# A Trainium2 encoder block: the mixer stage laid out anew, with the state-space group beside the k, v, q projections and its half of the output product beside attention

**Trace summary.** The page is one execution under the profiler, slowest core; times in us unless marked ns, Lnnn a source line. Parts: engine busy times, 40 slices in busy tenths (PEclk is TensorE's granted clock), DMA queues, the critical chain, the costliest instruction groups (busy, mean ns, idle before and its releaser), DMA issues.

```text
span 1660.2 us, 22264 instructions
## 1 busy us (share of the span) xinstructions
PE 1619.3 (98%) x7680; PEld 1332.2 (80%) x7680; DVE 1096.7 (66%) x1711; ACT 720.3 (43%) x1317; POOL 535.9 (32%) x953
## 2 busy tenths in 40 slices
PE   7999999999999999999997999999999999999997
PEld 5778888888888888787876788788888888888886
DVE  5866667766678888426575556866666566577765
ACT  6544443433434445336635434533333344344442
POOL 4004788778767876200053341000000000000011
PEclk8999999999999999999998999999999999999999
DMA  6345334433597544622463143233333333885443
GB/s 212 125 102 106 114 116 142 155 118 114 197 328 218 163 109 121 218 86 89 111 150 141 42 133 130 89 102 102 101 107 130 119 102 100 282 301 148 122 112 122
DMA packets 158537, 231.65 MB, mean 140 GB/s; under 512 B 18785, under 2 KB 97249, under 8 KB 154849
## 3 DMA queue, kind: packets, MB, share of 16 engines
q1 hardware_dynamic: 155360, 222.66, 41.8%
q0 software_dynamic: 3072, 7.62, 2.4%
HBM read 156.09 MB, written 74.15 MB: 139 GB/s over the span
## 4 chain that ended last, share of the span: by engine, by line
PE 88%; DVE 6%; ACT 1%; issue 1%; DMA 1%; POOL 1%; SPq 0%; POOLq 0%; DVEq 0%; ACTq 0%
PE bank L1148 28%; PE bank L1150 27%; PE bank L1149 27%; DVE hblo L2257 1%; PE bank L1515 1%; DVE ws_lo L2221 1%; PE bank L1457 1%; PE bank L1479 1%; PE bank L1502 0%; PE bank L1492 0%; DVE htmp L2168 0%; DVE d_lo L2391 0%; PE bank L1172 0%; PE bank L1435 0%; PE bank L1409 0%
## 5 line engine op out<-in xcount | busy, mean ns | idle before, releaser
L1148 PE MATMUL bank<-hbhi,ws_lo 128*128 128x512 f32 x1056 | 414.1, 392 | 9.2 <-DVE ws_lo L2221 4.9
L1150 PE MATMUL bank<-hbhi,ws_hi 128*128 128x512 f32 x1056 | 411.7, 390 | 0.0
L1149 PE MATMUL bank<-hblo,ws_hi 128*128 128x512 f32 x1056 | 411.7, 390 | 0.0
L2821 POOL TENSOR_TENSOR ssq<-ssq,sqt 128x512 f32<-128x512 f32 x25 | 38.0, 1518 | 673.3 <-ACT sqt L1665 672.0
L1148 PEld LDWEIGHTS bank<-hbhi,ws_lo 128*128 128x128 f32 x1056 | 198.7, 188 | 56.2 <-issue 7.0
L1148 PE MATMUL bank<-d_hi,ws_lo 128*128 128x512 f32 x616 | 240.6, 391 | 0.0
L1150 PE MATMUL bank<-d_hi,ws_hi 128*128 128x512 f32 x616 | 239.8, 389 | 0.0
L1149 PE MATMUL bank<-d_lo,ws_hi 128*128 128x512 f32 x616 | 239.7, 389 | 0.0
L1150 PEld LDWEIGHTS bank<-hbhi,ws_hi 128*128 128x128 f32 x1056 | 198.7, 188 | 41.9
L1149 PEld LDWEIGHTS bank<-hblo,ws_hi 128*128 128x128 f32 x1056 | 198.8, 188 | 41.1 <-issue 0.5
L1733 ACT ACTIVATE loc<-bank 128x512 f32<-128x512 f32 x160 | 95.6, 597 | 254.9 <-PE bank L1150 254.9
(11 more groups left out here) (304 smaller groups left out, 2623.6 us busy)
## 6 DMA issues: line engine op xcount, KB each, us to landing
b_scratch<-loc SPq DMA_DIRECT2D x42, 1024.0 KB, 7.4
d_in<-b_scratch SPq DMA_DIRECT2D x154, 256.0 KB, 3.3
raw2a<-in_ff_w_up_dram SPq DMA_DIRECT2D x44, 512.0 KB, 4.8
loc<-in_ff_w_gate_dram SPq DMA_DIRECT2D x36, 512.0 KB, 4.7
x_scratch<-xT SPq DMA_DIRECT2D x6, 2048.0 KB, 10.8
dw_lo_place<-in_ff_w_down_dram SPq DMA_DIRECT2D x8, 1024.0 KB, 8.0
xT<-x_scratch SPq DMA_DIRECT2D x8, 1024.0 KB, 6.6
x_in<-in_x_dram SPq DMA_DIRECT2D x8, 512.0 KB, 6.7
```

The source lines that it names most:

```text
L1148: nc.tensor.matmul(o, wl, rh, start=first, stop=False, skip_group_check=chain)
L1149: nc.tensor.matmul(o, wh, rl, start=False, stop=False, skip_group_check=chain)
L1150: return nc.tensor.matmul(o, wh, rh, start=False, stop=last, skip_group_check=chain)
L2821: pool.tensor_tensor(ssq_of(norm, h), ssq_of(norm, h), sqt_of(norm, a), ALU.add).then_inc(ssq_done, 1)
```

**Old kernel.**

- time of three executions: 1662.38 us median (1659.94 to 1662.72)
- span of the profiled execution, first to last instruction (the record has no separate time for it): 1660.2 us
- TensorE busy with matmuls: 1619.3 us, 98% of the span
- VectorE, ScalarE, GpSimd busy: 1096.7, 720.3, 535.9 us
- chain that ended last: PE 88%, DVE 6%, ACT 1%, others under 1% each or 1%
- mean granted TensorE clock: 0.990

**Reference program.**

```python
D_MODEL, SEQ, CHUNK, D_ATTN, D_SSM, HEAD_DIM, D_FF = 1024, 1024, 64, 512, 512, 64, 2816
N_Q_HEADS, N_KV_HEADS, N_SSM_GROUPS, SSM_GROUP_CH, SSM_STATE = 8, 2, 32, 16, 64
...
x = x + 0.5 * swiglu(rms_norm(x, ff1_norm), ff1_w_gate, ff1_w_up, ff1_w_down)
h = rms_norm(x, mix_norm)
proj = h @ w_in                       # q 512, k 128, v 128, u 512 columns
attn = banded_sink_attention(q, k, v, sink)   # each chunk of 64 rows sees itself and the chunk before
ssm = s5_ssm_glu(u, ...)              # below
mixed = concatenate([rms_norm(attn, attn_out_norm), rms_norm(ssm, ssm_out_norm)], axis=-1)
x = x + mixed @ w_out
x = x + 0.5 * swiglu(rms_norm(x, ff2_norm), ff2_w_gate, ff2_w_up, ff2_w_down)
return rms_norm(x, final_norm)
...
def s5_ssm_glu(u, ...):               # 32 groups of 16 channels, 64 complex states each
    states = scan over rows of  s = lam_bar * s + b_bar @ u
    y = real(c @ states) + d_skip * u
    z = gelu(y)
    return z * sigmoid(z @ w_glu + b_glu)
```

**Change tried.** The order of work in the mixer is new; the arithmetic is the same. The projection goes u, k, v, first half of q; the state-space steps E, K, I, Y lie between its half units, then come the gate product and the second half of q (its upper four input tiles, the norm of the state-space group, then its lower four). The output product is cut in two: the state-space half is 16 pieces (`ssm_piece`, p0 to p15) put between the attention steps, each added to x by VectorE as it is done, and the attention half (`att_part`) is 16 pieces behind the attention norm, added likewise, so VectorE makes 32 additions to x where it made 16. `fill` is gone. Buffers are placed anew in SBUF; u is stored with its channels in another order, so that each quarter comes back by one transfer and not by eight; the steps K to Y and the transposed v windows take the four banks 4 to 7 in turn. Cut to its core:

```diff
-IN_WHAT = [("k", 0), ("v", 0)] + [("q", i) for i in range(4)] + [("u", i) for i in range(4)]
...
+IN_WHAT = {0: ("u", 0), 1: ("u", 1), 2: ("u", 2), 3: ("u", 3), U_K: ("k", 0), U_V: ("v", 0),
+           U_QA: ("q", 0), U_QA + 1: ("q", 1), U_QB: ("q", 2), U_QB + 1: ("q", 3)}
...
-N_FF1, N_MIX, N_ATT, N_SSM, N_FF2, N_END = range(6)
...
+N_FF1, N_MIX, N_SSM, N_ATT, N_FF2, N_END = range(6)
...
-WITH_PE = {(6, 0): steps("v0 v1"), (7, 0): steps("v2 v3"), (10, 0): steps("E0 E1 E2"), (11, 0): steps("E3 E4 E5"),
-           (12, 0): steps("E6 E7 S0"), (13, 0): steps("S1"), (14, 0): steps("S2"), (14, 1): steps("T0"),
-           (15, 0): steps("T1 S3"), (15, 1): steps("V0"), (16, 0): steps("S4 T2"), (16, 1): steps("V1"),
-           (17, 0): steps("S5 T3 V2"), (17, 1): steps("S6"), (18, 0): steps("T4 V3"), (18, 1): steps("S7 V4 T5"),
-           (19, 1): steps("V5 T6")}
-WITH_ACT = {9: steps("e0 e1 e2"), 10: steps("e3 e4 e5"), 11: steps("e6 e7 X0"), 12: steps("X1"), 13: steps("C0 X2 C1 O0"),
-            14: steps("X3"), 15: steps("C2 O1 X4"), 16: steps("C3 O2 X5"), 17: steps("C4 O3 X6 O4"),
-            18: steps("C5 X7 O5 C6")}
-WITH_DVE = steps("A0 w8 A1 B0 B1 A2 w9 A3 B2 A4 B3 A5 B4 W0 A6 B5 A7 B6 B7")
-MIXER_PE = steps("K0 K1 V6 K2 K3 I0 T7 I1 V7 I2 f0 I3 f1 Y0 f2 Y1 f3 Y2 f4 Y3")
-MIXER_ACT = steps("k0 k1 k2 k3 O6 k4 k5 k6 k7 C7 O7 W1 s0 s1 s2 s3 s4 s5 s6 s7 y0 y1 g0 W2 y2 g1 y3 g2 g3")
-MIXER_DVE = steps("d0 d1 d2 d3 d4 d5 d6 d7 R0 W1 R1 R2 R3 b3 a0 a1 z0 z1 W2 z2 z3")
...
-FILL, N_FILL_ATT = (20, 24, 8, 12, 6), 2
...
+IN_ORDER = [(0, 0), (1, 0), (2, 0), (0, 1), (1, 1), (2, 1)] + [(u, h) for u in range(3, U_GLU) for h in range(2)]
+N_FIRST = len(IN_ORDER)
+IN_ORDER += [(u, h) for u in (U_QB, U_QB + 1) for h in range(2)]
+END_IN = {u: IN_ORDER.index((u, 1)) + 1 for u in IN_WHAT}
+IN_BANK = [1, 3, 5] + [(o + 1) % 2 for o in range(3, N_FIRST)] + [2, 3, 1, 0]
+WITH_PE = {(4, 0): steps("E0 E1 E2 E3"), (5, 0): steps("E4 E5 E6 E7"), (6, 0): steps("K0"), (6, 1): steps("I0"),
+           (7, 0): steps("I1 K1"), (7, 1): steps("I2"), (8, 0): steps("K2"), (8, 1): steps("K3"), (9, 0): steps("I3"),
+           (9, 1): steps("Y0"), (10, 1): steps("Y1"), (11, 1): steps("Y2"), (12, 0): steps("Y3"),
+           (13, 1): steps("v0 v1 v2 v3")}
...
+MIXER_DVE = steps("W3 D0 W4 d0 d1 W5 R0 R1 d2 d3 R2 W6 d4 d5 d6 d7 R3 b3 W7 W8 v0 v1 v2 v3 z0 z1 W9 z2 z3 W10")
...
+GATED_ACT = ([("G", 0), ("G", 1), ("S", 0), ("G", 2), ("S", 1), ("G", 3), ("S", 2), ("W", 11), ("G", 4), ("S", 3)]
+             + [("G", 5), ("S", 4), ("G", 6), ("S", 5), ("G", 7), ("S", 6), ("S", 7), ("W", 12), ("R", 0), ("R", 1)])
+GATED_DVE = [("G", 0), ("G", 1), ("G", 2), ("G", 3), ("W", 11), ("G", 4), ("G", 5), ("G", 6), ("G", 7), ("W", 12), ("R", 0), ("R", 1)]
...
+ATT_PE = steps("S0 p0 S1 p1 S2 p2 T0 p3 V0 S3 T1 p4 V1 S4 T2 p5 V2 S5 T3 p6 V3 S6 T4 p7 V4 S7 T5 p8 V5 T6 p9 V6 p10 T7 p11 V7"
+               " p12 p13 n0 n1 p14 r0 p15")
+ATT_ACT = steps("X0 X1 C0 W13 X2 O0 W14 C1 X3 O1 C2 X4 O2 W15 C3 X5 O3 C4 X6 O4 s0 s1 C5 X7 O5 s2 s3 C6 O6 W16 C7 O7 s4 s5 s6 s7 W17 n0 n1 h0 h1 h2 h3 W18 h4 h5 h6 h7 W19")
+ATT_DVE = steps("A0 p0 A1 B0 p1 p2 A2 W13 B1 p3 W14 A3 B2 p4 A4 B3 W15 p5 A5 B4 p6 A6 B5 p7 A7 B6 p8 a0 B7 p9 p10 W16 p11"
+                " a1 p12 W17 p13 n0 p14 h0 h1 h2 h3 p15 W18 n1 h4 h5 h6 h7 W19")
...
-EARLY_BANKS, LATE_BANKS = [5, 6, 7], [6, 7, 5, 0, 1, 6, 7, 5, 0, 1, 6, 7, 5, 0, 1, 6, 7, 4, 5, 0, 1, 6, 7, 4]
...
 def bank_of(n):
-    return EARLY_BANKS[n % 3] if n < N_EARLY else LATE_BANKS[n - N_EARLY]
+    return 4 + n % 4
...
-GLU_BANK = [0, 1, 2, 5]
...
-OUT_ORDER = [(n, 0) for n in range(3)] + [(n, 1) for n in range(3)] + [(n, h) for h in range(2) for n in range(3, KD)]
-OUT_BANK = [0, 1, 2, 4, 5, 6]
...
+GLU_BANK = [4, 5, 6, 7]
...
+OUT_ORDER = [(n, h) for h in range(2) for n in range(KD)]
+ATT_BANK = [0, 1, 2, 4, 5, 6]
+SSM_BANK = [6, 7, 5]
...
+        ffn_loads(0, first_in)
+        sp.wait_ge(down_taken, 28)
+        sp.dma_start(xs_d[:, :, hs(0)], xT[:, :, hs(0)]).then_inc(x_parked, 16)
+        sp.dma_start(xs_d[:, 4:8, hs(1)], xT[:, 4:8, hs(1)]).then_inc(x_parked, 16)
+        load_in(2)
+        sp.wait_ge(down_out, 28)
+        sp.wait_ge(eb_stored, 4 * 32 + 16)
+        sp.dma_start(ebs[:, :, :, :], eb_d).then_inc(eb_loaded, 16)
         for i in range(2):
-            sp.dma_start(xT[:, 4 * i:4 * i + 4, :], xs_d[:, 4 * i:4 * i + 4, :]).then_inc(x_parked, 16)
-        for n in range(2, N_OUT):
-            load_out_unit(n)
+            sp.wait_ge(cl_stored[i], 16 * (NJ // 2))
+        sp.dma_start(CL[:, :, :, :], cl_d).then_inc(cl_loaded, 16)
+        load_in(3)
+        sp.wait_ge(down_taken, 32)
+        sp.dma_start(xs_d[:, 0:4, hs(1)], xT[:, 0:4, hs(1)]).then_inc(x_parked, 16)
+        load_in(4)
+        store_u(0)
+        load_csn(0)
+        load_u8(0)
+        load_in(5)
+        store_u(1)
+        load_csn(1)
+        load_u8(1)
+        store_u(2)
+        load_csn(2)
+        load_u8(2)
+        load_csn(3)
+        store_k(0)
+        load_in(6)
+        load_m(0)
+        store_k(1)
+        load_in(7)
+        load_m(1)
+        store_u(3)
+        load_u8(3)
+        store_k(2)
+        load_m(2)
+        load_glu(0)
+        store_k(3)
+        sp.wait_ge(k_stored, 64)
+        sp.dma_start(biast[:, :, :], bias_c).then_inc(bias_loaded, 16)
+        load_m(3)
+        store_y(0)
+        load_y(0)
+        load_glu(1)
+        store_y(1)
+        load_y(1)
+        store_y(2)
+        load_y(2)
+        store_y(3)
+        load_y(3)
+        load_in(U_QB)
+        load_in(U_QB + 1)
+        load_out_unit(U_SSM)
+        load_out_unit(U_SSM + 1)
+        sp.wait_ge(glu_out, 8)
+        for i in range(4):
...
-        def fill(i):
-            if i < N_FILL_ATT:
-                pe.wait_ge(o_taken, 8)
-            else:
-                pe.wait_ge(y_taken, 2)
-            for n in range(FILL[i]):
-                nc.tensor.matmul(bank[4][:, 0:P], ident[:, :], ident[:, :], start=True, stop=True)
+        def ssm_piece(i):
+            n, h = i // 2, i % 2
+            u = U_SSM + n // 2
+            hi, lo = w_split(u)
+            pe.wait_ge(w_lo_done, u + 1)
+            if i >= 3:
+                pe.wait_ge(mix_taken, i - 2)
+            elif i == 2:
+                pe.wait_ge(h_tmp, split_before(N_ATT))
+            else:
+                pe.wait_ge(glu_tanh, 8)
+            for k in range(4):
+                if i == 0:
+                    wait_lo(pe, split_before(N_SSM) + 2 * (k + 1))
+                c = slice(k * 256 + n % 2 * P, k * 256 + n % 2 * P + P)
+                last = mm3(bank[SSM_BANK[i % 3]][:, :], hi[:, c], lo[:, c], hT_hi[:, 4 + k, hs(h)], hT_lo[:, 4 + k, hs(h)],
+                           k == 0, k == 3, True)
+            last.then_inc(mix_out, 1)
         step = {"K": blocks_k, "E": transposes_e, "I": inject, "Y": outputs_y,
-                "S": scores, "T": transposes_p, "V": weighted, "v": windows_v, "f": fill}
-        seen = set()
-        for o, (n, h) in enumerate(IN_ORDER):
...
+        for o in range(N_FIRST):
+            u, h = IN_ORDER[o]
...
+            if o < 3:
+                pe.wait_ge(down_taken, takes(0, N_PROD - 1))
+            elif o == 3:
+                pe.wait_ge(down_taken, takes(0, N_PROD - 1) + 1)
+            elif o == 4:
+                pe.wait_ge(proj_taken, 1)
+            else:
+                pe.wait_ge(proj_taken, o - 1)
+            tiles = {0: split_before(N_MIX), 3: split_before(N_MIX) + KD}.get(o)
+            project(u, h, bank[IN_BANK[o]][:, :], range(KD), True, True, tiles,
+                    lambda: [step[kind](b) for kind, b in WITH_PE.get((o, 1), ())]).then_inc(proj_out, 1)
             second_half(N_MIX)(o)
...
+        for o in range(N_FIRST, len(IN_ORDER)):
+            u, h = IN_ORDER[o]
+            if o < N_FIRST + 2:
+                pe.wait_ge(scanned, 32)
+            else:
+                pe.wait_ge(proj_taken, o - 3)
+            last = project(u, h, bank[IN_BANK[o]][:, :], range(4, KD), True, False)
+            if o == N_FIRST + 1:
                 norm_sum(N_SSM, 0)
                 norm_sum(N_SSM, 1)
+        last.then_inc(proj_high, 1)
+        norm_spread(N_SSM, 0)
+        norm_spread(N_SSM, 1)
+        for o in range(N_FIRST, len(IN_ORDER)):
+            u, h = IN_ORDER[o]
+            project(u, h, bank[IN_BANK[o]][:, :], range(4), False, True).then_inc(proj_out, 1)
+        for kind, b in ATT_PE:
+            step[kind](b)
+        def att_part(i, ks):
+            n, h = OUT_ORDER[i]
...
+            elif i == 3:
+                pe.wait_ge(o_taken, 8)
+            elif i < 6:
+                pe.wait_ge(mix_taken, N_SSM_OUT - 5 + i)
+            else:
+                pe.wait_ge(mix_taken, N_SSM_OUT + i - 5)
+            for k in ks:
+                if n < 3:
+                    wait_lo(pe, split_before(N_ATT) + 4 * h + k + 1)
+                c = slice(k * 256 + n % 2 * P, k * 256 + n % 2 * P + P)
```

(289 more changed lines are left out.)

503 lines of the change are left out of this document (196 added, 307 removed).

**Forecast.** TensorE was taken to set the mixer's end wherever it is fed. From 1662.4 us, 33 us to be had less 5 us of new waits gave 28 us net and 1634 us, range 1624 to 1646.

**Outcome.** About level: a run takes 0.44% less time than it did.

| | before | after |
|---|---|---|
| time, median | 1662.38 us | 1654.84 us |
| ratio to before | | 0.9956, 95% interval 0.9944 to 0.9968 |
| span of the profiled execution | 1660.2 us | 1654.5 us (its time: 1656.16 us) |
| TensorE busy | 1619.3 us | 1610.4 us |
| mean granted clock | 0.990 | 0.988 |

The account below looks back on a forecast made before the run.

Parts of the forecast that it names:

- 33 us as to be had in the mixer: Mixer path behind the last u unit: 17.0 fill, 8.6 y trip, 2.3 state-space norm, about 5 us of low clocks.
- 5 us of new waits: Mixer: waits for VectorE's recurrence between injections and at the three norms together give back about 5 us.
- What the change removes: Behind the last u unit: fill goes, needed products cover the y trip and state-space norm; 33 us with clock losses.
- The recurrence on VectorE: Between I0 and I3: VectorE, full there, paces the bank rotation of K, I and Y; 1 to 3 us of waits.
- The norms: Waits of 1 to 2 us each at state-space and attention norms, 1 us at the last, whose pieces are half as long.
- 16 more additions to x: Beside attention on VectorE: they should fit; no separate cost was given.
- Two rivals: Follow-up theories about attention: a loop of about 9 us per step; ScalarE's exponentials counting in full, 8 to 12 us less.

**Why the prediction was wrong.**

The prediction said 1634 us, and the time was 1654.84 us, a gain of 7.5 us where 28 were forecast. It put 33 us as to be had in the mixer and 5 us of new waits against them. Two terms failed that it put at nothing: a loss at the front of the mixer, and waits in attention, for which it looked at VectorE's additions alone.

- **What the change removes** was right. The 17.0 us of fill matmuls are gone, the waits of 8.6 and 2.3 us for the trip of y and the state-space norm no longer appear, and TensorE is busy for all of the stretch in which y makes its trip.
- **The recurrence on VectorE** was given 1 to 3 us of TensorE's waits between the injections of u, because it would pace the banks, with six halves of 2.6 us as cover (the order of steps has five). TensorE's idle time there is 3.0 us, so the number came out, but by luck. Only 0.4 us is a wait for VectorE. The other 2.66 us is the last injection, which started at 750.15 us, just as the last quarter of u was back from DRAM (750.1 us); its store had stood for 4.4 us behind transfers of K blocks in the same queue. This is read from the trace; no run tested it.
- **The norms** were given 1 to 2 us each at the state-space and the attention norm and 1 us at the last. There was no wait at the state-space norm, 0.3 us at the attention norm and 1.3 us at the last, and 1.6 us at the first scores, which had no term.
- **The front of the mixer was left out.** The sum has no term for the way in which the weights of the four u units are now split into a high part (ScalarE) and a low part (VectorE): each part is written with its channels in another order, a step of eight float32 values between neighbours. That made each split 2.18 us on ScalarE and on VectorE, where 1.05 and 1.22 us are usual. Two of them, 4.22 us where the kernel before had 2.36, stand on VectorE ahead of the last results of the feed-forward, so the norm that opens the mixer came late: TensorE waited 5.9 us and then ran at a clock of 0.64 for 10 us. With only the write order put back, which leaves u's channels in another order and so serves as a measurement alone, the kernel took 1649.3 us: about 5.5 us lost here. The Trainium skill, "SBUF — State Buffer", section "Door 1: The DMA port swizzle", says that accesses which step to a new line of 16 bytes each time pay a penalty, and that float32 can be stepped by four values for free; here the step is 32 bytes, and the trace agrees with a price of a factor of 1.8 to 2.1. The runs have only this step and the straight one.
- **Attention was the main miss.** The prediction said that the 16 more additions to x "fall beside attention and should fit". They do fit: with twelve of them cut to one column the kernel took 1655.0 us, no change. What did not fit is the order of VectorE's instructions. The low halves of three weight splits stood there ahead of scoring and normalising steps that were ready, and waited for ScalarE's high halves, which ScalarE does only behind its exponentials: 1.48 us once and 3.21 us once, and 1.22 us for each split besides. So the normalised weights came late and TensorE waited 6.4 us for them in four places. In all it stood idle for 9.6 us from 860 to 950 us, with clocks of 0.93, 0.90 and 0.83 in the three windows from 880 to 910 us, where the kernel before shows 1.00 and no wait in its attention steps. There half units of 5.2 us, or halves of them, lay between the steps; the pieces that lie there now take 2.6 us. That the longer products hid such delays is likely, but no run shows it. With only the three splits moved behind the normalising in VectorE's order, the same instructions took 1647.2 us, the clock stayed at 1.00 in attention and TensorE waited 1.0 us for the normalising: 7.6 us lost to the place of the splits. The Trainium skill, "PSUM — Partial Sum Buffer", section "Engine vs sequencer instructions", calls the queues of ScalarE, VectorE and GpSimd strictly first in, first out; the trace agrees, with VectorE standing idle for 3.21 us ahead of one split, and taking scores that were ready at 896.1 us only at 900.23 us.
- **Two rivals fell.** That attention's loop through the three engines takes 9 us per step by itself: with all state-space pieces moved behind attention, so that no product lies between its steps, it ran at 5.9 to 7.1 us per step, but for one at 9.1 us with two splits in it. The loop is not far off as a limit, though: without cover attention took 63 us, at clocks of 0.58 to 0.83, and 62 us with the pieces between and the splits moved. That ScalarE's exponentials set the pace: with half as many, twice as wide, the kernel took 1652.3 us, 2.5 us less, and VectorE's two waits for splits were shorter by 1.1 us each.
- **What is left.** With the straight write and the moved splits together the kernel takes 1641.6 us, 20.8 us under the kernel before and 7.6 us over the forecast. TensorE is still idle for 8.7 us from 690 to 980 us in that run, against the 5 us of new waits that the prediction set: 2.5 us at the last injection, 1.6 us at the first scores, 1.9 us from 900 to 910 us late in attention, 1.4 us at the last norm, and smaller ones. What each of them costs was not tested.

The main cause of the small gain, then, is one of order and layout and not of work: 13.2 of the 20.5 missing us come back when the u splits are written straight and three weight splits stand behind attention's normalising in VectorE's order. Of these the second keeps the result as it is; the first is a measured loss for which no working layout was tried.

**What to carry to other kernels.**

Where long products between dependent steps are replaced by short ones, read the order of every engine that takes part in the steps: an instruction that waits for another engine holds up all that is ready behind it, and belongs where its engine waits in any case, here behind the normalising. An engine that is 60 to 86% busy can still be late through its order alone. A queue of transfers has an order too: a store that another engine needs can stand behind transfers that could wait. A layout that saves transfers can cost the instruction that has to write it; price the new write from the trace before it goes on an engine that stands ahead of a norm.

**What the runs showed of the hardware.**

A copy or subtraction of 128x1024 float32 whose write steps by 32 bytes took 2.18 us on ScalarE and VectorE, against 1.06 and 1.22 us with a straight write; VectorE's also reads the high part with that step. Of TensorE's waits inside attention, one of 1.99 us was followed by eight transposes in 1.97 us and one of 2.28 us by eight in 1.45 us; behind waits of 1.1 us they took the usual 1.03 to 1.10 us. With all pieces moved behind attention the clock granted there was 0.58 to 0.83. From 860 to 950 us of the kernel after the change TensorE was idle for 9.6 us, and clocks below 1.00 took about 5 us more, an estimate from the windows.
